# The end of a two-layer encoder step: output halves, one output tensor, early function tables

### Which function is being tuned?

```python
def conv_ffn(h, buf, w_up, conv_w, conv_b, w_down):
    T = h.shape[1]
    u = h @ w_up
    ue = jnp.concatenate([buf.astype(u.dtype), u], axis=1)
    c = ue[:, 0:T] * conv_w[0]
    for j in range(1, CONV_W):
        c = c + ue[:, j:j + T] * conv_w[j]
    c = c + conv_b
    g, val = jnp.split(c, 2, axis=-1)
    y = (jax.nn.silu(g) * val) @ w_down
    return y, ue[:, -(CONV_W - 1):]
...
        y, b = conv_ffn(rmsnorm(x, norm_ffn[layer]), ffn_buf[layer], ffn_w_up[layer],
                        ffn_conv_w[layer], ffn_conv_b[layer], ffn_w_down[layer])
        x = x + y
...
    y = rmsnorm(x, norm_final)
```

### What was edited?

Five things are done. The last chunk's down products are ordered by output half first. The final gain and scale are one VectorE operation for columns 0 to 511, while ScalarE scales columns 512 to 1023. The two output tensors become one of 82 rows; SyncE stores its left half, ScalarE's own DMA queue its right half. A dummy activation of one column loads the next function table in four places. One of the last two low-part subtractions stands behind the column copy of the last chunk. Some semaphores are also merged (not shown).

```diff
+        def load_table(act, function):
+
+            act.activation(EPSC[:, 2:3], EPSC[:, 0:1], function)
...
 def ffn0_act(act):
             act.activation(RB[:, HIST:T], RB[:, HIST:T], ACT.Exp, scale=-0.5).then_inc(rstd, 1)
+            load_table(act, ACT.Silu)
...
                     act.activation(YH[:, p, :], CB[2 * p % 4][:, :], ACT.Copy).then_inc(y_hi, 1)
+            load_table(act, ACT.Ln)
...
-        OUT_DVE = 640
+        OUT_DVE = 512
...
             order = [(j, a, f) for j in range(2) for a in range(3) for f in range(2)]
             if last:
-                order[6:] = [(1, a, f) for f in range(2) for a in range(3)]
+                order = [(j, a, f) for f in range(2) for j in range(2) for a in range(3)]
             for x, (j, a, f) in list(enumerate(order))[first:end]:
-                if x == 0 or last and x == 6:
+                if x == 0 or last and x == 3:
                     pe.wait_ge(y1_lo, i + j + 1)
...
-                if x in (5, 11):
+                if x in ((8, 11) if last else (5, 11)):
                     mm.then_inc(tile_used, 1)
-                if last and x == 8:
+                if last and x == 5:
                     mm.then_inc(rows_half, 1)
...
 def ffn1_act(act):
             act.activation(RT[:, 1:2], RT[:, 1:2], ACT.Exp, scale=-0.5).then_inc(rstd, 1)
+            load_table(act, ACT.Silu)
             act.wait_ge(kept, 1)
...
+            load_table(act, ACT.Ln)
             for f in range(2):
                 act.wait_ge(y_sum, f + 1)
...
             act.activation(YO[:, OUT_DVE:D], XT[:, OUT_DVE:D], ACT.Copy, scale=RT[:, 3:4]).then_inc(y_sum, 1)
+            act.wait_ge(y_sum, 4)
+            act.dma_start(O["y"][:, OUT_DVE:D], YO[:, OUT_DVE:D]).then_inc(s_out, 16)
...
 def ffn1_dve(v):
-                    rest_to(v, NTILES if c == NCH - 2 else ahead(i, 10 if i > 1 else 8))
+                    rest_to(v, NTILES - 2 if c == NCH - 2 else ahead(i, 10 if i > 1 else 8))
...
-                rest_to(v, ahead(i, (10, 10, 12)[min(i, 2)]))
+                if i != NCH - 1:
+                    rest_to(v, ahead(i, (10, 10, 12)[min(i, 2)]))
...
             v.tensor_tensor(XT[:, 512:D], YO[:, 512:D], GF[:, 512:D], ALU.mult).then_inc(y_sum, 1)
-            v.tensor_tensor(XT[:, 0:512], YO[:, 0:512], GF[:, 0:512], ALU.mult).then_inc(kept, 1)
             v.wait_ge(rstd, 5)
-            v.wait_ge(kept, 3)
-            v.tensor_scalar(YO[:, 0:OUT_DVE], XT[:, 0:OUT_DVE], RT[:, 3:4], None, ALU.mult).then_inc(y_sum, 1)
+            v.scalar_tensor_tensor(out=XT[:, 0:512], in0=YO[:, 0:512], scalar=RT[:, 3:4], in1=GF[:, 0:512],
+                                   op0=ALU.mult, op1=ALU.mult).then_inc(y_scaled, 1)
...
 def final_sp(sp):
-            sp.wait_ge(y_sum, 5)
-            sp.dma_start(O["y_p"], YO[E:N1, :]).then_inc(s_out, 16)
-            sp.dma_start(O["y_s"], YO[0:SL, :]).then_inc(s_out, 16)
+            sp.wait_ge(y_scaled, 1)
+            sp.dma_start(O["y"][:, 0:OUT_DVE], XT[:, 0:OUT_DVE]).then_inc(s_out, 16)
```

More of the change, by code:

```diff
@@ L210, in build @@
         ONEH = sb("ones_over_dv", [128, 128])
-        EPSC = sb("eps", [128, 2])
+        EPSC = sb("eps", [128, 3])
         NW = sb("vectors", [128, NVEC])
@@ L356, in build @@
         ones_set = sem("ones_set")
-        g2_hi, low_hi, low_lo = (sem(n) for n in ("g2_hi", "low_hi", "low_lo"))
+        gate_hi, low_lo = sem("gate_hi"), sem("low_lo")
         xh0, xl0 = sem("xh0"), sem("xl0")
@@ L363, in build @@
         front_full, front_free = sem("front_full"), sem("front_free")
-        z_abs, z_exp, z_ln, la_done = (sem(n) for n in ("z_abs", "z_exp", "z_ln", "la_done"))
+        z_abs, z_log, la_done = (sem(n) for n in ("z_abs", "z_log", "la_done"))
         silu_r, qr_used = sem("silu_r"), sem("qr_used")
@@ L383, in build @@
         tile_used, rows_half, q_rows, qt_full, q_cols = (sem(n) for n in ("tile_used", "rows_half", "q_rows", "qt_full", "q_cols"))
-        vt_full, vt_done, vs_full, vs_done, sk_new, rbq = (sem(n) for n in ("vt_full", "vt_done", "vs_full", "vs_done", "sk_new",
-                                                                           "rbq"))
+        values_turned, values_set, sk_new, rbq = (sem(n) for n in ("values_turned", "values_set", "sk_new", "rbq"))
         own_keys, q_zero = sem("own_keys"), sem("q_zero")
@@ L393, in build @@
         y1_raw, y1_hi, y1_lo, tails1 = (sem(n) for n in ("y1_raw", "y1_hi", "y1_lo", "tails1"))
-        y_sum, tap0c = sem("y_sum"), sem("tap0c")
+        y_sum, y_scaled, tap0c = sem("y_sum"), sem("y_scaled"), sem("tap0c")
         POOL_SQ = 3
@@ L758, in front_act @@
             act.wait_ge(s_con, 32)
-            act.activation(GW[:, :], G2[:, :], ACT.Copy).then_inc(g2_hi, 1)
+            act.activation(GW[:, :], G2[:, :], ACT.Copy).then_inc(gate_hi, 1)
             act.wait_ge(ones_set, 2)
@@ L771, in front_act @@
             act.wait_ge(front_free, 1)
-            act.activation(GLS[:, :], GLF[:, :], ACT.Copy).then_inc(low_hi, 1)
+            act.activation(GLS[:, :], GLF[:, :], ACT.Copy).then_inc(gate_hi, 1)
             round_to(act, 6)
@@ L782, in front_act @@
             act.wait_ge(z_abs, H)
-            act.activation(AB[:, :, :], AB[:, :, :], ACT.Exp, scale=-1.0).then_inc(z_exp, 1)
-            act.wait_ge(z_exp, 1)
-            act.activation(AB[:, :, :], AB[:, :, :], ACT.Ln, bias=1.0).then_inc(z_ln, 1)
+            act.activation(AB[:, :, :], AB[:, :, :], ACT.Exp, scale=-1.0).then_inc(z_log, 1)
+            act.wait_ge(z_log, 1)
+            act.activation(AB[:, :, :], AB[:, :, :], ACT.Ln, bias=1.0).then_inc(z_log, 1)
             round_to(act, T_R + 2)
@@ L914, in front_dve @@
             rest_to(v, 1)
-            v.wait_ge(g2_hi, 1)
+            v.wait_ge(gate_hi, 1)
             v.tensor_tensor(GW[32:64, :], G2[32:64, :], f32(GW[32:64, :]), ALU.subtract)
@@ L932, in front_dve @@
             keys(0)
-            v.wait_ge(low_hi, 1)
+            v.wait_ge(gate_hi, 2)
             v.tensor_tensor(GLS[64:96, :], GLF[64:96, :], f32(GLS[64:96, :]), ALU.subtract).then_inc(low_lo, 1)
@@ L951, in front_dve @@
             rest_to(v, T_R + 1)
-            v.wait_ge(z_ln, 1)
+            v.wait_ge(z_log, 2)
             v.wait_ge(front_free, F_Z[-1] + 1)
@@ L1443, in att_pe @@
             pe.wait_ge(log_ms, 3)
-            pe.transpose(PS[0:SL, 1, 384:512], VF[:, 0:SL], ident).then_inc(vs_full, 1)
+            pe.transpose(PS[0:SL, 1, 384:512], VF[:, 0:SL], ident).then_inc(values_turned, 1)
             for i, c in enumerate((E + CH, E)):
@@ L1448, in att_pe @@
                 mm = pe.transpose(PS[0:CH, GST, 256 + 128 * i:384 + 128 * i], VF[:, c + 128:c + AKEYS], ident)
-            mm.then_inc(vt_full, 1)
+            mm.then_inc(values_turned, 1)
             pe.wait_ge(x_own, KT)
@@ L1461, in att_pe @@
             query_half(pe, 3, 4)
-            pe.wait_ge(vt_done, 1)
+            pe.wait_ge(values_set, 2)
             turn_own(pe, 1)
@@ L1467, in att_pe @@
             query_half(pe, 6, 8)
-            pe.wait_ge(vs_done, 1)
+            pe.wait_ge(values_set, 1)
             att_turn(pe, 1)
@@ L1620, in att_act @@
             act.activation(QR[:, 0:512], PS[0:N1, Q_BANKS[0], :], ACT.Copy).then_inc(q_rows, 1)
-            act.wait_ge(vs_full, 1)
+            act.wait_ge(values_turned, 1)
             act.wait_ge(q_zero, 2)
             act.activation(VS[0:SL, :, :].rearrange("p g (a d) -> p g a d", a=2),
-                           twice(PS[0:SL, 1, 384:512]), ACT.Copy).then_inc(vs_done, 1)
-            act.wait_ge(vt_full, 1)
+                           twice(PS[0:SL, 1, 384:512]), ACT.Copy).then_inc(values_set, 1)
+            act.wait_ge(values_turned, 2)
             for j, n in enumerate((128, CH)):
@@ L1630, in att_act @@
                                     twice(PS[0:n, GST, 256 * j + 128:256 * j + 256]), ACT.Copy)
-            mm.then_inc(vt_done, 1)
+            mm.then_inc(values_set, 1)
             own_rows(act, 0)
@@ L2166, in _ @@
             ffn1_pe(pe)
-OUTPUTS = (("y_p", (CH, D)), ("y_s", (SL, D)), ("gla_p", (DK, H, DV)), ("gla_s", (DK, H, DV)),
+OUTPUTS = (("y", (N1, D)), ("gla_p", (DK, H, DV)), ("gla_s", (DK, H, DV)),
            ("k_new", (HD, KVH, N0)), ("v_new", (KVH * HD, N0)), ("k_s", (WIN - SL, KVH * HD)),
@@ L2316 @@
     got = [{name: r.results[c][f"out_{name}"] for name, _ in OUTPUTS} for c in range(CORES)]
-    y_p = np.concatenate([g["y_p"] for g in got])[None]
-    y_s = np.stack([g["y_s"] for g in got])
+    y_p = np.concatenate([g["y"][E:N1] for g in got])[None]
+    y_s = np.stack([g["y"][0:SL] for g in got])
     gla_p = got[-1]["gla_p"].transpose(1, 0, 2)[None, None]
```

### What does the profiler show before the change?

The page is one execution under the profiler, slowest core; times in us unless marked ns, Lnnn a source line. Parts: engine busy times, 40 slices in busy tenths (PEclk is TensorE's granted clock), DMA queues, the critical chain, the costliest instruction groups (busy, mean ns, idle before and its releaser), DMA issues.

```text
span 566.8 us, 11850 instructions; the slowest of 8 cores (565.0 to 566.8 us)
## 1 busy us (share of the span) xinstructions
PE 536.4 (95%) x3681; PEld 476.3 (84%) x3681; DVE 435.4 (77%) x745; ACT 334.3 (59%) x579; POOL 165.3 (29%) x314
## 2 busy tenths in 40 slices
PE   3999999999999999999999999999998989988993
PEld 2999999999999999999999999999876545545552
DVE  3868745797896859999999991478575779998994
ACT  5575632553456657676776760576576675756553
POOL 4100600412300224555555520121720015352531
PEclk9999999999999999999999999999999999998999
DMA  7954632202130898555554444756589899997501
GB/s 185 317 171 154 204 112 75 76 2 76 56 126 8 264 327 282 170 184 161 177 176 163 147 157 153 211 177 198 176 235 306 274 322 317 338 342 224 190 1 31
DMA packets 30926, 102.92 MB, mean 182 GB/s; under 512 B 3814, under 2 KB 6298, under 8 KB 30864
## 3 DMA queue, kind: packets, MB, share of 16 engines
q1 hardware_dynamic: 30064, 100.84, 55.5%
q0 software_dynamic: 656, 1.29, 0.9%
q10 hardware_dynamic: 144, 0.02, 0.0%
HBM read 100.30 MB, written 1.95 MB: 180 GB/s over the span
## 4 chain that ended last, share of the span: by engine, by line
PE 76%; DVE 6%; issue 6%; ACT 5%; DMA 3%; POOL 2%; SPq 1%; ACTq 0%; DVEq 0%; POOLq 0%
PE ps L505 34%; PE ps L1247 12%; PE ps L659 8%; DVE w_lo L487 3%; ACT w_hi L478 3%; DMA w_raw<-in_w_tiles 3%; PE ps L1883 3%; POOL conv_out L2113 2%; PE ps L1185 2%; PE ps L1912 2%; PE ps L1416 2%; PE ps L548 2%; PE ps L1879 1%; DVE conv_out L2012 1%; PE ps L700 1%
## 5 line engine op out<-in xcount | busy, mean ns | idle before, releaser
L487 DVE TENSOR_TENSOR w_lo<-w_raw,w_hi 128x1024 fp32r<-128x1024 f32 (+1 forms) x173 | 205.4, 1213 | 8.2 <-ACT w_hi L478 7.9
L478 ACT ACTIVATE w_hi<-w_raw 128x1024 fp32r<-128x1024 f32 (+1 forms) x173 | 172.8, 1037 | 14.7 <-PE ps L505 10.7
L505 PE MATMUL ps<-x_act_hi,w_hi 128*128 128x274 f32 x488 | 142.6, 292 | 0.4 <-DVE x_act_lo L1310 0.4
L505 PE MATMUL ps<-x_act_lo,w_hi 128*128 128x274 f32 x488 | 141.8, 291 | 0.0
L505 PE MATMUL ps<-x_act_hi,w_lo 128*128 128x274 f32 x488 | 141.5, 290 | 0.0
L505 PEld LDWEIGHTS ps<-x_act_lo,w_hi 128*128 128x128 f32 x488 | 92.5, 190 | 0.1
L505 PEld LDWEIGHTS ps<-x_act_hi,w_hi 128*128 128x128 f32 x488 | 92.0, 189 | 0.7 <-issue 0.6
L505 PEld LDWEIGHTS ps<-x_act_hi,w_lo 128*128 128x128 f32 x488 | 92.1, 189 | 0.0
L2113 POOL TENSOR_SCALAR conv_out<-up_cols,conv_taps 128x82 f32<-128x82 f32 x42 | 33.9, 817 | 99.7 <-DVE up_cols L2056 99.7
L1247 PE MATMUL ps<-gated_hi,w_hi 128*128 128x274 f32 x176 | 51.0, 290 | 0.0
L1247 PE MATMUL ps<-gated_lo,w_hi 128*128 128x274 f32 x176 | 51.0, 290 | 0.0
(11 more groups left out here) (335 smaller groups left out, 1143.1 us busy)
## 6 DMA issues: line engine op xcount, KB each, us to landing
w_raw<-in_w_tiles SPq DMA_DIRECT2D x176, 512.0 KB, 6.1
w_raw<-in_w_tiles SPq DMA_DIRECT2D x8, 384.0 KB, 3.1
x_act<-in_x_act SPq DMA_DIRECT2D x8, 137.0 KB, 4.2
x_hist<-in_x_hist SPq DMA_DIRECT2D x8, 127.0 KB, 5.2
consts<-in_consts SPq DMA_DIRECT2D x1, 731.0 KB, 10.1
sample_state<-in_state_gla SPq DMA_DIRECT2D x1, 512.0 KB, 6.1
out_gla_p<-prompt_state_new SPq DMA_DIRECT2D x1, 512.0 KB, 2.8
out_gla_s<-sample_state_new SPq DMA_DIRECT2D x1, 512.0 KB, 3.6
```

The costliest lines, as they stand in the source:

```text
L478: act.activation(WH[HSLOT[m]][:, 0:width(m)], WRAW[SLOT[m]][:, 0:width(m)], ACT.Copy).then_inc(w_hi, 1)
L487: v.tensor_tensor(WL[SLOT[m]][:, 0:w], WRAW[SLOT[m]][:, 0:w], f32(WH[HSLOT[m]][:, 0:w]), ALU.subtract)\
L505: mm = pe.matmul(out, w[SLOT[n] if w is WL else HSLOT[n]][:, c], x[:, k, cols], start=k == 0 and a == 0, stop=k == KT - 1 and a == 2)
```

### How long did it take before?

| what | value |
|---|---|
| time, median of 3 runs | 568.36 us (568.15 to 568.37) |
| time of the profiled execution | 568.39 us |
| span of its slowest core (core 3) | 566.8 us; the other cores 565.0 to 566.4 |
| TensorE busy, share of the span | 95% |
| VectorE, ScalarE, GpSimd busy | 77%, 59%, 29% |
| DMA share of the stretch 455 to 510 us | 0.99 to 1.01 (322 to 333 GB/s) |
| TensorE busy, 545 to 567 us | 12.67 of 22 us, granted clock 0.94 |
| last down product begins | 558.55 us, 0.40 us long |
| Ln, Exp of the last scale begin | 561.98 us, 562.36 us |
| scaling of the last rows begins | 562.71 us (ScalarE, 384 columns, 0.62 us), 562.74 us (VectorE, 640 columns, 0.55 us) |
| stores of prompt and sample rows issued | 563.40 us, 564.06 us |

### Did it help?

Change in run time: +0.63%.

The kernel after takes 572.29 us (median of 6 runs, 571.79 to 573.32), the kernel before 568.59 us in the same series. The ratio is 1.0063 with a 95% interval of 1.0050 to 1.0077: the change costs 3.7 us.

A forecast was written before the change was run, and what follows sets the result against it. The prediction took a chain of short, little-overlapping steps to set the end, with DMA saturated at the last stage's start. Its terms summed to -2.3 of 568.36, giving 566.1 us, 8 in 10 between 565.2 and 567.0.

The forecast's parts named there:

- The store: End of kernel: stores leave together instead of 0.66 us apart; with two queues sharing the engines, estimated -0.3 us.
- The way it might go wrong: Moved SiLU load delays last stage's first splits, two stores land 1.5 us later than one: 568.9 us; slower 0.02.
- The table load between squares and logarithm: End of kernel: loaded early, the table load falls into ScalarE's wait for the last sums, -1.28 us.
- scaling 512 columns: Final scaling at the end: scaling 512 columns with the gain in one operation costs about +0.1 us.
- The moved subtraction: Last chunk: one low-part subtraction runs behind the column copy, so taps begin near 552.3 instead of 552.97, -0.6 us.
- The order by output half: Last down products: first sum comes forward, but TensorE waits a moment for the second low part, about 0.
- The early SiLU table: Start of last stage: moved load nearly fits the 1.23 us wait ahead of splits; only -0.2 of 1.28 us counted.

### Why was the prediction wrong?

The main cause of the measured outcome is the row count of the new store. The one output tensor is stored as 82 rows, halo rows included, and stores of 82 rows are moved by 2 of the 16 DMA engines (share 0.13 for 8 us, 42 to 50 GB/s once it runs). The two old stores of 64 and 16 rows used all of them (share above 0.9 at their height, 0.63 and 164 GB/s over two microseconds). From the issue of the stores to the end it took 9.4 us in place of 3.4. Put into the old kernel by itself, one store of 82 rows cost 5.9 us (574.6 against 568.7 us). With the rows of the new kernel stored as 64 and 16 again, on the same two queues, it took 566.96 us, 1.8 us less than the old kernel; with 80 rows stored at once it took 566.22 us, with 79 rows 579.25 us.

The Trainium skill states the rule on the page DMA: Bandwidth & Descriptors, section "Why a DMA increments its semaphore by 16 and not by 1": a DMA is dealt to the largest number of engines up to 16 that divides the size of the outermost dimension on both sides. This case agrees: by the surplus packets (packets of a queue beyond its rows) and by the share of busy time, 82 rows give 2 and 79 give 1, while 80, 64 and 16 give 16. The largest power of two would give the same counts here. The same section says that each engine that takes part ends with a write to the semaphore. The surplus packets, 2, 1 and 16 for a store, look like these writes.

Point by point, with four rows of the kernel before on which the comparisons below rest (core 3):

```profile
543.57 0.49 DVE L2056 COPY up_cols<-ps 128x328 f32<-128x328 f32 x1
...
552.50 0.81 POOL L2113 TENSOR_SCALAR conv_out<-up_cols,conv_taps 128x82 f32<-128x82 f32 x2 [4.10 <-DVE up_cols L2056]
...
555.55 0.24 DVE L2036 TENSOR_TENSOR gated_lo<-conv_out,gated_hi 128x82 fp32r<-128x82 f32 x1 [0.15 <-issue]
...
559.83 0.63 ACT L1972 ACTIVATE up_rows<-y_rows 82x512 f32<-82x512 f32 x1
```

- **The store, the step that failed.** The prediction took the landing times of the old stores, 2.8 and 2.4 us, over to the new ones and expected 0.3 us to be saved as both leave together. It carried a duration from transfers of 64 and 16 rows to transfers of 82 without asking what in the shape the duration depends on. The stores did leave together, by 561.36 us on the profiled core, but the end came 9.4 us after their issue instead of 3.4: the term of -0.3 us was +6 us. Leaving together was worth something where the row count let it: with 80 rows in each store, 3.0 us passed from issue to end, against 3.5 in the old kernel (means of the eight cores).
- **The way it might go wrong.** The prediction's own bad outcome, 568.9 us, had two parts. One was two stores landing late, which is the right place, but it counted 1.5 us for it and gave a wrong reason: the two queues did not slow each other, as stores on both land in 2.3 to 2.8 us when the row counts are multiples of 16. The other was that the moved SiLU load delays the first weight splits of the last stage for good. It delayed them by 0.19 us, and by its second chunk the stage was 1.0 us ahead.
- **The table load between squares and logarithm (1.28 us forecast): right.** From the start of the last square to the issue of the stores took 3.57 us before (559.83 to 563.40) and 2.38 us after (558.96 to 561.34), 1.19 us less. That is the 1.28 us of the load less 0.10 us for scaling 512 columns instead of 384 on ScalarE (0.72 against 0.62 us), both as forecast.
- **The moved subtraction: right in kind, 0.5 us instead of 0.6.** The column copy is VectorE's copy of a chunk's up products, turned to columns. From that of the last chunk but one to the first low part of the last chunk took 11.98 us before (543.57 to 555.55) and 11.47 us after (543.04 to 554.51). The taps on VectorE began 0.85 us sooner after that copy (9.40 to 8.55 us). But GpSimd, which forms a part of the first tap at that time, took 1.66 us for it beside the moved subtraction (at 550.84) and 0.81 us without (at 552.50 in the kernel before), and VectorE waited 0.31 us for it.
- **The order by output half: nearly nothing, as forecast, and a little on the wrong side.** The first sum comes earlier, but from the first low part to the last square it took 4.28 us before (555.55 to 559.83) and 4.45 us after (554.51 to 558.96). The prediction named the mechanism, TensorE waiting for the second low part; the cost was 0.17 us.
- **The three together.** The stretch from the column copy of the last chunk but one to the issue of the stores shrank from 19.80 to 18.29 us, mean of the eight cores of each profiled run. In the three other kernels with this end (the rows stored as 64 and 16, as 80, and as 79) it was 18.29 to 18.33. So 1.5 us were gained where 1.8 had been forecast.
- **The early SiLU table (0.2 us forecast): larger at first.** VectorE's first copy of the stage's input columns (at 445.65 us on the slowest core before) lies ahead of the load. From it to the column copy of the stage's second chunk took 22.73 us before and 21.76 after, the same on every core within 0.02 us, so about 1.0 us of the 1.28 was saved there. At the column copy of the last chunk but one 0.3 us of it was left in the kernel after (98.12 to 97.78 us, mean of cores) and 0.6 to 0.8 in the other three kernels with the change (97.31 to 97.50). Why some of it is lost on the way was not tried.

The pieces other than the store are read as differences between traces; none of them was run by itself, and each trace is one execution.

Up to the issue of the stores the sum came out near the forecast: 2.0 us of gain forecast, and on the mean of cores they are issued 2.2 us earlier (562.37 to 560.14 us). That is partly luck. 1.5 us of it come from the end and 0.3 from the stage before, but 0.4 were already gained ahead of that stage, where the prediction counted nothing. The store then takes back 6 us.

### What carries over to other kernels?

A store's duration belongs to its shape, not only to its bytes: 80 rows of 2 KB on each of two queues took 6 us less than 82. Before two transfers are merged, look at the row count of the merged one, and keep its outermost size a multiple of 16, by leaving out rows that nobody reads or by cutting it as 64 + 16 (adding rows was not tried). In these traces, the share of DMA engines while nothing else moves, and the packets beyond the row count, told how many engines a transfer had. Where the work before a store becomes faster and the span doesn't shrink, compare the times from issue to end first.

### What was not expected of the hardware?

- Two rows more than 80, or one fewer, cost more than all the 2.2 us gained ahead of the store: stores of 80, 82 and 79 rows, nearly the same bytes, left SyncE waiting 2.3, 8.8 and 15.2 us.
- Two queues with 82 rows each kept the share at 0.13, as one queue did, and not at 0.25: the queues of SyncE and ScalarE used the same two engines. The Trainium skill, page DMA: Bandwidth & Descriptors, section "Issuing engines are not separate DMA queues", says that DMAs started by different engines run on the same 16 DMA engines. The trace agrees, by that share.
- One DMA engine moved 23 to 26 GB/s in a steady stretch (79 rows), two together 42 to 50 (82 rows on two queues).
- The first tap on GpSimd took twice as long, 1.66 us in place of 0.81, when a subtraction ran on VectorE beside it.
